# Order of VectorE's sums at the start of four stages of block products, and the slots of the strips in one feed-forward

### Which function is being tuned?

```python
def ffn_sublayer(h, pre_g, post_g, w_up, conv_w, w_down):      # 1024 -> 2*2816 -> 1024, in each layer of block one
    u = rms_norm(h, pre_g)
    z = jnp.einsum("bld,df->blf", u, w_up)
    z = causal_depthwise_conv(z, conv_w)
    g, up = jnp.split(z, 2, axis=-1)
    y = jnp.einsum("blf,fd->bld", jax.nn.silu(g) * up, w_down)
    return h + rms_norm(y, post_g)
...
def _swiglu(xm, w_in, w_out):                                  # twice in block two
    a, u = jnp.split(xm @ w_in, 2, axis=-1)
    return (jax.nn.silu(a) * u) @ w_out
...
        ml = (jax.nn.silu(c) @ ada_w[l] + ada_b[l]).reshape(B, N_MOD, 1, D)
```

### What does the change do?

In the first block, VectorE forms the token sums and the sums of the first strip before the taps of group 0, the sums of the second strip between the groups' taps, and copies the parameters out of bank 5 after both; TensorE waits for the token sums at the third product of the first strip and no longer ahead of it. In the second block, group 1's strip is summed before group 0 is multiplied out. In its first feed-forward the strips of groups 1 to 10 and the down strips lie in slots 3 and 0, those of `ada` in 1 and 2, and each `ada` product comes one place later: none after group 0, and one, with the last two turns, after the last down strip. `load`, `seven_products`, `assemble` and the helpers of sums are otherwise as before.

```diff
@@ loads (SyncE) @@
-                    if extra:
-                        extra(g)
+                    if extra and g:
+                        extra(g - 1)
                 for u in range(4):
...
-                    if extra and u < 3:
-                        extra(11 + u)
+                    if extra:
+                        extra(10 + u)
 
             def ada(g):
                 for half in range(2):
-                    load((3 + half) % 4, strip(w_ada, (8 + 2 * g + half) * SW))
-
-            ffn(w_f1, w_f1o, lambda g: 1, ada)
+                    load(1 + half, strip(w_ada, (8 + 2 * g + half) * SW))
+
+            ffn(w_f1, w_f1o, lambda g: 3 if g else 1, ada)
@@ TensorE @@
-                def summed_tokens():
-                    if fresh_tokens:
-                        eng.wait_ge(S.tsum, p.next(S.tsum))
+                def summed_tokens(i):
+                    if tokens[i]:
+                        eng.wait_ge(S.tsum, p.next(S.tsum, tokens[i]))
...
-                summed_tokens()
+                summed_tokens(0)
                 product(bank[z][:, 0:w], sums_of(0), sums(0)).then_inc(S.prod, p.inc(S.prod))
...
-                eng.wait_ge(S.tsum, p.next(S.tsum))
                 for n in range(18):
-                    strip_products((2 + n) % 4, n, T1 // 2, layer_tokens, TBL)
+                    strip_products((2 + n) % 4, n, T1 // 2, layer_tokens, TBL, n == 0)
...
-                        if g == 1:
-                            eng.wait_ge(S.tsum, p.next(S.tsum))
...
-                    if extra:
-                        extra(g)
+                    if extra and g:
+                        extra(g - 1)
...
-                    if extra and u < 3:
-                        extra(11 + u)
+                    if extra:
+                        extra(10 + u)
...
-                ada_products(5, 3)
+                ada_products(5, 1)
@@ ScalarE: the same order and slots @@
...
@@ VectorE @@
-                if l == 0:
-                    copy_parameters(1, 5)
-                else:
-                    copy_parameters2(5)
-
                 def up(g, n):
...
                 eng.sem_inc(S.ws_free, p.inc(S.ws_free))
-                up(0, 0)
                 token_sums(layer_tokens, [TBL[:, i] for i in range(4)])
                 last_sums(2, 0)
+                up(0, 0)
+                last_sums(3, 1)
                 up(1, 1)
-                last_sums(3, 1)
+                counted = {x: c for x, c in p.count.items() if x.startswith(("half", "done", "free", "land"))}
+                if l == 0:
+                    copy_parameters(1, 5)
+                else:
+                    copy_parameters2(5)
+                p.count.update(counted)
                 for g in range(2, 11):
                     up_products(g)
...
                     else:
-                        group(g, slot(g), 2 * g)
                         for i in range(2):
                             p.skip(S.land[slot(0) + i], 16)
                         weight_sums(slot(1), 2)
-                    if extra:
-                        p.skip(S.done[3])
-                        p.skip(S.done[0])
+                        group(g, slot(g), 2 * g)
+                    if extra and g:
+                        p.skip(S.done[1])
+                        p.skip(S.done[2])
...
-            ffn(2 * SEQ, lambda g: 1, 0, lambda: modulation(8, 16, 48, norm_at=(1,), gate_at=(0, 1)))
+            ffn(2 * SEQ, lambda g: 3 if g else 1, 0, lambda: modulation(8, 16, 48, norm_at=(1,), gate_at=(0, 1)))
```

More of the change, by code:

```diff
@@ L718, in u1, with seven_products @@
                 return U[:, kk, 0:T1]
-            def seven_products(chain, kt, w, slots, left, right, sums, ready=(1, 0, 0), fresh_tokens=False, hidden=False):
+            def seven_products(chain, kt, w, slots, left, right, sums, ready=(1, 0, 0), tokens=(0, 0, 0, 0), hidden=False):
                 x, y, z = CHAIN[chain]
@@ L759, in seven_products @@
                     eng.wait_ge(S.wsum, p.next(S.wsum, ready[1]))
-                summed_tokens()
+                summed_tokens(1)
                 eng.wait_ge(S.snap, p.next(S.snap))
                 product(bank[x][:, 0:w], sums_of(1), sums(1), True).then_inc(S.prod, p.inc(S.prod))
-                summed_tokens()
+                summed_tokens(2)
                 product(bank[y][:, w:2 * w], strip_half(1, 1), sums(3)).then_inc(S.prod, p.inc(S.prod))
@@ L768, in seven_products @@
                 product(bank[z][:, 0:w], sums_of(3), right(1, 1), True, slots).then_inc(S.prod, p.inc(S.prod))
-                summed_tokens()
+                summed_tokens(3)
                 eng.wait_ge(S.snap, p.next(S.snap))
@@ L772, in seven_products, with strip_products @@
                 p.skip(S.snap)
-            def strip_products(r, n, w, tokens, sums):
-                seven_products(r % 2, 4, w, (r,), lambda i: WS[n % 2][:, i], tokens, lambda i: sums[:, i])
+            def strip_products(r, n, w, tokens, sums, first=False):
+                seven_products(r % 2, 4, w, (r,), lambda i: WS[n % 2][:, i], tokens, lambda i: sums[:, i],
+                               tokens=(first, 0, 0, 0))
             def down_products(n, w, slots, left, hidden, sums):
                 seven_products(n % 2, SK, w, slots, left, hidden,
-                               lambda i: hidden(0, 1) if i == 2 else sums[:, min(i, 2)], (1, 1, 2), n == 0, True)
+                               lambda i: hidden(0, 1) if i == 2 else sums[:, min(i, 2)], (1, 1, 2), (n == 0,) * 4, True)
             def ada_products(b, r):
@@ L1091, in ffn @@
                     elif g:
-                        if g == 1:
-                            eng.wait_ge(S.tsum, p.next(S.tsum))
                         for i in range(2):
                             if extra:
-                                strip_products(r + i, 2 * g + i, SEQ, all_tokens, TB)
+                                strip_products((r + i) % 4, 2 * g + i, SEQ, all_tokens, TB, (g, i) == (1, 0))
                             else:
-                                strip_products(r + i, 2 * g + i, P, latent_tokens, TBF)
+                                strip_products((r + i) % 4, 2 * g + i, P, latent_tokens, TBF, (g, i) == (1, 0))
                     else:
@@ L1125, in ada @@
                     ada_turn(17)
-            ffn(u2, 2 * SEQ, lambda g: 1, ada)
+            ffn(u2, 2 * SEQ, lambda g: 3 if g else 1, ada)
             square_sum(2 * SEQ)
@@ L1888, in ffn @@
                         for i in range(2):
-                            snapshots((slot(g) + i) % 2, n // 2, (SN if extra else SNF)[:, i], (slot(g) + i,))
+                            snapshots((slot(g) + i) % 2, n // 2, (SN if extra else SNF)[:, i], ((slot(g) + i) % 4,))
                         eng.wait_ge(S.cg_in, p.next(S.cg_in))
@@ L1908, in ada @@
             def ada(g):
-                ada_rows(5, 3, 4 + g)
+                ada_rows(5, 1, 4 + g)
                 if g:
@@ L1914, in ada @@
                     ada_turn(17)
-            ffn(2 * SEQ, lambda g: 1, 0, 0, ada)
+            ffn(2 * SEQ, lambda g: 3 if g else 1, 0, 0, ada)
             norm(2 * SEQ, 1, 3)
@@ L2564, in strassen_group @@
                     kept = SN if extra else SNF
-                    weight_sums(r + 1, 2 * g + 1)
+                    weight_sums((r + 1) % 4, 2 * g + 1)
                     assemble(r % 2, n // 2, kept[:, 0], lambda t: SG2[:, g % 2, t, 0:n], (S.order_dve, S.cg_in), (r,))
@@ L2579, in hidden @@
                         eng.wait_ge(sem, p.now(sem))
-                    assemble((r + 1) % 2, n // 2, kept[:, 1], lambda t: CU[:, t, 0:n], (S.order_dve, S.order_dve), (r + 1,), hidden)
+                    assemble((r + 1) % 2, n // 2, kept[:, 1], lambda t: CU[:, t, 0:n], (S.order_dve, S.order_dve), ((r + 1) % 4,), hidden)
                 eng.wait_ge(S.u, p.now(S.u))
```

### What did one profiled run look like?

One profiled execution on the slowest core, in us unless ns is written; L12 is line 12 of the kernel. 1 busy time (PEld: TensorE's weight loads), 2 busy tenths in 40 slices (PEclk: granted clock), 3 DMA queues, 4 the chain that ended last, 5 costly groups with the idle time before them and its releaser, 6 DMA issues.

```text
span 2153.7 us, 30331 instructions
## 1 busy us (share of the span) xinstructions
PE 2053.1 (95%) x12383; PEld 1802.4 (84%) x12383; DVE 1035.9 (48%) x2090; ACT 530.0 (25%) x1245; POOL 183.4 (9%) x240
## 2 busy tenths in 40 slices
PE   7998999999899999999999989999999979989997
PEld 5777999877689998888888867887888868879997
DVE  4424987471379964333334434332334450036665
ACT  2343332233423322111110022232233230012210
POOL 5110240011024400000000001000000000000000
PEclk9999999999999999999999999999999999999998
DMA  5344454343434534444452433322212213444552
GB/s 168 97 157 136 143 169 157 105 139 109 152 130 163 167 128 137 157 156 157 156 170 94 149 111 114 104 79 79 79 59 63 75 40 126 148 137 160 174 166 70
DMA packets 274611, 273.55 MB, mean 127 GB/s; under 512 B 11022, under 2 KB 272378, under 8 KB 274474
## 3 DMA queue, kind: packets, MB, share of 16 engines
q1 hardware_dynamic: 273258, 268.30, 38.5%
q0 software_dynamic: 1216, 3.32, 0.5%
HBM read 270.38 MB, written 1.08 MB: 126 GB/s over the span
## 4 chain that ended last, share of the span: by engine, by line
PE 88%; DVE 7%; ACT 2%; DMA 1%; issue 1%; SPq 0%; POOL 0%; DVEq 0%; ACTq 0%; POOLq 0%
PE bank L726 43%; PE bank L713 13%; PE bank L1134 9%; PE bank L1304 5%; PE bank L827 3%; PE bank L882 2%; PE bank L934 1%; PE bank L1318 1%; PE bank L1290 1%; PE bank L791 1%; PE bank L1354 1%; PE bank L799 1%; PE bank L893 1%; PE bank L1070 1%; PE bank L1064 1%
## 5 line engine op out<-in xcount | busy, mean ns | idle before, releaser
L726 PE MATMUL bank<-arena,SQ 128*128 128x136 f32 (+2 forms) x2176 | 342.5, 309 | 2.6 <-DVE SQ L2271 1.7
L726 PEld LDWEIGHTS bank<-arena,SQ 128*128 128x128 f32 x2176 | 307.9, 191 | 20.1 <-issue 1.9
L726 PE MATMUL bank<-arena,W 128*128 128x136 f32 (+2 forms) x1664 | 253.5, 305 | 3.4 <-issue 3.4
L726 PEld LDWEIGHTS bank<-arena,W 128*128 128x128 f32 x1664 | 229.6, 191 | 15.1 <-issue 3.8
L713 PE MATMUL bank<-U,W 128*128 128x272 f32 (+2 forms) x864 | 199.8, 393 | 7.1 <-DVE SQ L2909 3.7
L713 PEld LDWEIGHTS bank<-U,W 128*128 128x128 f32 (+1 forms) x864 | 162.6, 189 | 43.4 <-issue 6.2
L726 PE MATMUL bank<-U,W 128*128 128x136 f32 (+2 forms) x1216 | 188.5, 309 | 8.1 <-DVE arena L2256 6.2
L726 PEld LDWEIGHTS bank<-U,W 128*128 128x128 f32 x1216 | 170.2, 194 | 17.2 <-DVE arena L2256 7.1
L1624 ACT ACTIVATE H<-bank 128x256 f32<-128x256 f32 (+1 forms) x192 | 63.6, 331 | 439.9 <-PE bank L726 439.9
L1134 PE MATMUL bank<-W,U 128*128 128x256 f32 (+1 forms) x512 | 100.5, 355 | 0.0
L726 PE MATMUL bank<-U,SQ 128*128 128x136 f32 (+2 forms) x608 | 98.2, 304 | 0.0
(11 more groups left out here) (369 smaller groups left out, 2995.6 us busy)
## 6 DMA issues: line engine op xcount, KB each, us to landing
W<-in_ffn_w_up_dram SPq DMA_DIRECT2D x44, 1024.0 KB, 5.1
W<-in_ffn_w_in_dram SPq DMA_DIRECT2D x44, 1024.0 KB, 5.1
W<-in_ada_w_dram SPq DMA_DIRECT2D x36, 1024.0 KB, 5.1
W<-in_mix_w_in_dram SPq DMA_DIRECT2D x36, 1024.0 KB, 5.2
W<-in_w_in_dram SPq DMA_DIRECT2D x22, 1024.0 KB, 5.1
W<-in_ffn_w_down_dram SPq DMA_DIRECT2D x16, 1408.0 KB, 6.3
W<-in_ffn_w_out_dram SPq DMA_DIRECT2D x16, 1408.0 KB, 6.6
W<-in_w_out_dram SPq DMA_DIRECT2D x8, 1024.0 KB, 10.1
```

Of the source, the lines that this page charges most:

```text
L726: last = mm(o, a(k), b[:, k], start=not adds and k == 0, stop=k == kt - 1, skip_group_check=True)
```

### What were the times without the change?

| what | before |
|---|---|
| time, median of 3 | 2153.83 us |
| profiled execution: its time, its span | 2155.77 us, 2153.7 us |
| TensorE busy (PE) | 2053.1 us, 95% |
| VectorE busy (DVE) | 1035.9 us, 48% |
| ScalarE busy (ACT) | 530.0 us, 25% |
| GpSimd busy (POOL) | 183.4 us, 9% |
| mean granted TensorE clock | 0.982 |
| chain that ended last | PE 88%, DVE 7%, ACT 2%, DMA 1%, issue 1% |
| block products (L726) on that chain | 43% |

### Did it help?

The kernel needs nearly the same time, 0.3% less.

The changed kernel takes 2149.07 us (median of 10 runs, 2145.69 to 2149.99) beside 2154.91 us of the kernel before (median of 10, 2153.72 to 2157.14). The ratio is 0.997, with a 95% interval of 0.996 to 0.998: faster by 5.8 us. The forecast was 2139 us, 2133 to 2145 us. The two profiled executions differ by 6.6 us (2155.77 and 2149.18 us).

What follows compares the result with a forecast made beforehand. The prediction took TensorE, busy 95% of the span, to bound the kernel. It summed 7.5 us (first block), 6 us (first feed-forward) and 1.7 us (second) to 15 us, giving 2139 us, between 2133 and 2145.

Steps and rivals of the forecast that it cites:

- TensorE bounds the kernel: Whole kernel: TensorE is busy 95% of the span, so its idle stretches at the four places touched are on the path.
- First block, 6.2 us for two waits: Both layers, start of the block products: TensorE's two waits for VectorE's token sums, the longer 3.8 us, both go.
- First block, 4.2 us for the low clock behind the waits: After each wait the granted clock is 0.54 and 0.50 for about 4 us, costing 1.7 and 2.5 us.
- First block, 3 us left for VectorE's lateness: VectorE's work is only reordered, so TensorE next meets the third strip's sums; 3 us of the gain is left there.
- Second block, first feed-forward, 6 us: Gain from group 1's strips summed early, the last ada product and turns moved, and 44 products sped up: together 6 us.
- The idle 1.92 us ahead of the block products: Second block, first feed-forward: group 1's strips land early and are summed before group 0 is multiplied out; 1.92 us goes.
- the slow run of 44 products behind the turns: Second block, first feed-forward: 11.43 us against 9.66 for the same 44 products; gives back 1.5 us.
- the ada product that moved, with its turns, behind the last down strip: First feed-forward: moved into TensorE's 3.56 us wait for the squares; of about 4 us moved some 2.5 are hidden.
- Second feed-forward, a wait of 1.7 us to go: Second block, second feed-forward: TensorE loses its wait of 1.7 us.
- The way to a slower kernel that the forecast named: Third strip's sums and falling clock stall TensorE; turns delay the gate stage 4 us; about 2159 us; chance of slower 0.02.

### Why was the forecast wrong?

The measured outcome is 2149.07 us beside 2154.91 us, 5.8 us faster (ratio 0.997, 0.996 to 0.998), where about 15 us were forecast. By the traces the second block gained 10.1 us and the first block lost 3.4 us. The main cause: in the first block the wait that the change takes away was not what bound TensorE. The first strip's fourth product waits for ScalarE's copy of a bank, which stands in program order behind the silu of group 1, which waits for VectorE's taps; this product started 24.29 us after the tokens' scaling in layer 0 before and 25.19 us after the change. So TensorE reached the product early and stood still there, 4.7 us in each layer, and the clock fell in that wait. With the change in the second block alone the kernel took 2145.4 us; with that in the first block alone 2159.07 us, slower than before by 0.17% (0.07% to 0.26%).

Point by point:

- The forecast held that TensorE bounds the kernel, being busy 95% of the span, and that therefore all its idle stretches are on the path. The busy share is 95% in both kernels, but this is the step that failed. The forecast took the idle time ahead of the first product for time on the path. It was slack: TensorE would have stood still three products later instead, and now does. With both waits for the token sums gone and the fourth product even 0.4 us earlier than before (the second strip's sums put back behind the taps of group 1), layer 0 took 148.86 us, beside 148.90 before. An idle stretch is on the path only if the next thing that TensorE meets is ready earlier too.
- First block, 6.2 us for two waits: the waits went, and 9.4 us in two waits of 4.7 us behind the bank copy came in their place. Gain 0.
- First block, 4.2 us for the low clock behind the waits (0.54 and 0.50 for about 4 us; the forecast's 2.5 us for layer 1 is a little low, its rows give an estimate of 2.0 us in the first 4 us and 0.7 us in the next 6): with products that nobody reads put into these waits, in the kernel that has only the second block's part of the change, the clock was 1.00 and the layers took 148.89 and 149.30 us, to 0.01 us those of the same kernel without them. In layer 0 of the kernel before, the low clock had run out before the fourth product started. In layer 1 it held that product up by some 0.5 us, and the layer was 0.16 us longer than 149.30. So next to nothing of the 4.2 us was on the path. After the change it is: the granted clock falls to 0.50 in the 4.7 us wait, and from the fourth product to the next strip it takes 5.94 us instead of 3.81. With 9 products that nobody reads put into the new wait, that way took 3.81 us again and layer 0 took 149.82 us instead of 151.93.
- First block, 3 us left for VectorE's lateness, said to show at the third strip's sums: right in kind and wrong in spot and size. Not the third strip's sums but the copies of the first two strips' banks wait for VectorE. With the silu moved behind the first strip's copies, the wait of 4.7 us vanished there and came back one strip later as 5.5 and 7.2 us, and the kernel took 2152.44 us. That next copy waits for VectorE's assembly of the first strip, which in all orders that were run stands behind the taps of groups 0 and 1 and the copies of the parameters; whether an order with the assembly ahead of some of these would gain is not shown.
- What the forecast did not count: a TensorE that gets on faster lets GpSimd's sums for the third strip begin sooner, beside VectorE's work ahead of the assembly. With the silu moved, two taps took 1.40 and 1.39 us instead of 0.50, and the assembly started 30.43 us after the scaling's start instead of 28.43.
- VectorE's own order: the second strip's sums, put ahead of the taps of group 1, delay the silu. From the scaling's start to that silu it was 23.40 us before and 24.31 us after. With the sums put back behind these taps the fourth product started 1.3 us earlier than with the change and the kernel took 2146.46 us, with layers of 148.86 and 149.61 us. That is the time of the layers before, no less.
- Layer 0's account: 0.90 us for the later chain and 2.13 us for the half clock make its 3.03 us. Layer 1 lost only 0.4 us: its copies of parameters, some 2 us of small operations, left the front of VectorE's work, and its fourth product starts at 25.19 us instead of 26.22. The way from it to the next strip takes 5.48 us instead of 3.71, which makes 0.7 us of loss, and a wait further on in the layer is 0.4 us shorter (2.01 beside 2.40 us). With the first block's part alone the same layer lost 1.0 us. Keeping the clock up there with products that nobody reads gained nothing: two of the moved copies then ran beside GpSimd's sums and took 1.20 and 1.13 us instead of 0.17, TensorE waited 2.40 us for the assembly behind them, and the layer took 150.83 us instead of 149.82.
- Second block, first feed-forward, 6 us: it gained 7.8 us. The idle 1.92 us ahead of the block products went, and the slow run of 44 products behind the turns takes 9.74 us instead of 11.43, as forecast. The term that was too small is the ada product that moved, with its turns, behind the last down strip, of which 2.5 us were to be hidden: up to these 44 products the stage is 6.29 us shorter, which without the 1.92 us is 4.4 us moved, and from VectorE's last assembly to the gate product it is only 0.2 us longer (9.13 beside 8.94 us), so 4.2 us are hidden and not 2.5: the squares' mean product now comes at full clock and takes 1.10 us instead of 2.05.
- Second feed-forward, a wait of 1.7 us to go: it gained 2.3 us, 1.9 us of it here; from the first to the third product it is 1.79 us instead of 3.69. Where the other 0.4 us comes from is not shown.
- The way to a slower kernel that the forecast named, waits for the third strip's sums and a clock that falls again, holds half of what happened: a later wait and a fallen clock, but at the fourth product of the first strip, and 3.4 us in all.

The Trainium skill, in "TensorE: Matmul & The Clock Gate", section "Architectural detail: the array is 16× 32×32, not 1× 128×128", says that ScalarE and VectorE take their work strictly in order. By that rule, this case's trace agrees: after the change, ScalarE's copy of a bank that was full from about 219.5 us on was made at 225.82 us, behind the silu that started at 225.26 us.

### What carries over to other kernels?

Before a wait is counted as gain, follow the engine to the next two or three things that it will meet and ask when each becomes ready; the wait is worth only what the last of them allows. Look above all at an engine between the two (here ScalarE), whose program order ties a copy that somebody needs to an operation that waits for a third engine. A wait that is moved next to work on the path can bring its low clock there: here the low clock cost next to nothing in front of work that had slack, and 2.1 us in front of work that had none. Ask also what an engine that gets on faster sets off: here GpSimd's sums came beside VectorE's work and slowed it.

### What did the runs show of the hardware?

- Whether a wait of TensorE drops the clock was not a matter of its length alone. After 3.37 us of idling the granted clock was 1.00 in layer 0 and 0.50 in layer 1 of the same kernel; after 2.37 us in the kernel before it was 0.54; after 1.92 us and 1.75 us it stayed at 1.00.
- VectorE and GpSimd slow each other also where VectorE adds two tensors from SBUF: a token sum took 0.72 us alone and 1.67 to 1.78 us beside GpSimd's sums (which took 1.62 to 1.67 us instead of 1.27). Before, the four taps that ran beside them took 1.25 to 1.47 us instead of 0.36 to 0.50, so the new order moved this cost and did not remove it. The Trainium skill, in "VectorE: DVE Perf Modes", section "Two Vector instructions with no wait between them", has an operation with two SBUF inputs read the second one through an interface shared with GpSimd. By that, this case's trace agrees.
- A float32 product of 272 columns shows as two instructions of 0.23 us each: 19 products stand as 38 instructions in 8.87 us. The mean of a row is that of one such instruction and not of a product. The first two runs with products that nobody reads took the one for the other, and so filled the waits for twice as long as meant.
